# Output products of a gated recurrence regrouped by kind, and five stores awaited one stage later

## What was changed

In the recurrence's output the loop over the chunks, which held four products with the states and two with the scores, becomes two loops: for a pair of heads all 32 products with the states, then all 16 with the scores. Only the first product of a bank starts it (`start`), the others add. In the first stage the five last stores of the spectra (four of one part, and the context's) count on a semaphore of their own, `f_late`, and the stage's end waits for the other 14 only. VectorE waits for the five in the second stage, behind its first two subtractions, ahead of the third, which writes over what they read; the third stage's queue engine waits for them too, before it loads the spectra.

```diff
@@ project_and_recur, tensor
                 placed(pe, NS - 1, OUT_BANKS[ct][0] // 2)
+                outs = [m.ps[:, bank * 512:(bank + 1) * 512].rearrange("p (c v) -> p c v", v=DQ) for bank in OUT_BANKS[ct]]
                 for ch in range(LT):
-                    t = slice(ch * P, (ch + 1) * P)
-                    outs = [m.ps[:, bank * 512 + ch * DQ:bank * 512 + (ch + 1) * DQ] for bank in OUT_BANKS[ct]]
                     for dd in range(2):
                         for hh in range(2):
                             r = slice(hh * DQ, (hh + 1) * DQ)
-                            nc.tensor.matmul(outs[hh], m.qe[r, 2 * dd + ct, t], m.S[dd][r, ct, ch], start=(dd == 0),
-                                             stop=False, skip_group_check=True)
-                    for hh in range(2):
-                        h = 2 * ct + hh
-                        last = nc.tensor.matmul(outs[hh], m.att[:, ct, hh, ch, :], m.hi[:, ch, h * DQ:(h + 1) * DQ],
+                            nc.tensor.matmul(outs[hh][:, ch], m.qe[r, 2 * dd + ct, ch * P:(ch + 1) * P], m.S[dd][r, ct, ch],
+                                             start=(ch == 0 and dd == 0), stop=False, skip_group_check=True)
+                for hh in range(2):
+                    h = 2 * ct + hh
+                    for ch in range(LT):
+                        last = nc.tensor.matmul(outs[hh][:, ch], m.att[:, ct, hh, ch, :], m.hi[:, ch, h * DQ:(h + 1) * DQ],
                                                 start=False, stop=True, skip_group_check=True)
                 last.then_inc(s["out_done"], 1)
@@ project_and_recur, vector
             t.then_wait(dve, nc.vector.tensor_tensor(t2, b22, t1, ALU.subtract))
+            dve.wait_ge(m.f_late, 16 * 5)
             t.done(nc.vector.tensor_tensor(t3, b22, b12, ALU.subtract))
@@ attention, sync
             sp.wait_ge(m.z_late, 32)
+            sp.wait_ge(m.f_late, 16 * 5)
@@ modulate_filter_norm, sync
-                        sp.dma_start(f[:, part, g, ft], m.folded[ft][part][g]).then_inc(s["stored"], 16)
+                        sp.dma_start(f[:, part, g, ft], m.folded[ft][part][g]).then_inc(m.f_late if ft and part else s["stored"], 16)
             wait_taken(sp, PAIRS.index(("ctx", 0, 0)))
-            sp.dma_start(m.spectra_dram[:, 8192:], m.f_ctx.rearrange("p n c -> p (n c)")).then_inc(s["stored"], 16)
-            sp.wait_ge(s["stored"], 16 * 19)
+            sp.dma_start(m.spectra_dram[:, 8192:], m.f_ctx.rearrange("p n c -> p (n c)")).then_inc(m.f_late, 16)
+            sp.wait_ge(s["stored"], 16 * 14)
             sp.wait_ge(s["next_w"], 16)
...
```

More of the change, by code:

```diff
@@ L2951, in build @@
         m.z_late = ctx.enter_context(nc.semaphore("z_late"))
+        m.f_late = ctx.enter_context(nc.semaphore("f_late"))
         m.sw_sems = {n: ctx.enter_context(nc.semaphore(n)) for n in
@@ L2958, in build @@
             attention(nc, m, l)
-            m.used.append(m.z_late.num)
+            m.used += [m.z_late.num, m.f_late.num]
             mix_and_norm(nc, m, l)
```

## The computation

```python
def _gla_chunk_scan(q, k, v, logf, s0):
    ...
    def step(state, blk):
        qc, kc, vc, gc = blk
        b = jnp.cumsum(gc, axis=2)
        o_inter = jnp.einsum('nhtk,nhkv->nhtv', qc * jnp.exp(b), state)
        rel = jnp.where(lower, b[:, :, :, None, :] - b[:, :, None, :, :], -jnp.inf)
        att = jnp.einsum('nhtk,nhtsk,nhsk->nhts', qc, jnp.exp(rel), kc)
        o = o_inter + jnp.einsum('nhts,nhsv->nhtv', att, vc)
        ...

def _trunk_layer(x, cond, p, layer_idx, ctx_k, ctx_v, s0):
    ...
    h = _rmsnorm(x, p['norm_g'][0]) * (1.0 + sc1) + sh1
    z = jnp.einsum('bld,de->ble', h, p['w_in'].astype(F32))
    ...
    o_hg, s_fin = _hgrn_mixer(hq, hff, hfb, hi, hg, p['lb'], s0.astype(F32), p['hgrn_norm_g'])
    ...
    filt_f = _hyena_filters(L, p['hy_filt_w1'], p['hy_filt_b1'], p['hy_filt_w2'], p['hy_filt_b2'],
                            p['hy_filt_w3'], p['hy_filt_freq'])
    o_hy = _hyena_mixer(hy, filt_f, p['hy_skip'], p['hy_conv_w'], p['hy_conv_b'])
    mix = jnp.concatenate([o_hg, o_da, o_hy], axis=-1) @ p['w_out'].astype(F32)
    ...
```

## Baseline

| what | value |
| --- | --- |
| median of 3 runs | 3931.76 us (3926.28 to 3934.05) |
| profiled execution, its own time | 3934.05 us |
| its span | 3932.3 us |
| TensorE matmul busy (PE) | 3660.4 us, 93% |
| TensorE weight loads (PEld) | 3040.5 us, 77% |
| VectorE busy (DVE) | 1592.0 us, 40% |
| ScalarE busy (ACT) | 1182.0 us, 30% |
| GpSimd busy (POOL) | 323.1 us, 8% |
| mean granted TensorE clock, whole span | 0.957 |
| mean granted TensorE clock, 443 to 474 us (first layer's output products) | 0.61 |

### Its profile

How to read it: one execution, slowest core, us unless ns; L and a number is a source line. 1 busy time by engine, 2 the same in 40 slices (tenths; PEclk the granted TensorE clock), 3 DMA queues, 4 the chain that set the end, 5 groups by cost and what they waited for, 6 DMA issues and landing times. The chain is left out here.

```text
span 3932.3 us, 56701 instructions
## 1 busy us (share of the span) xinstructions
PE 3660.4 (93%) x23934; PEld 3040.5 (77%) x23934; DVE 1592.0 (40%) x2796; ACT 1182.0 (30%) x3036; POOL 323.1 (8%) x204
## 2 busy tenths in 40 slices
PE   8999999988959999999899999999798799999995
PEld 3678876666459999999737888766664699999995
DVE  5457446876341111111154493578753411111112
ACT  3453215862121111111144441168612211111112
POOL 2210040000000000000023001400000000000000
PEclk9999899989979999999999998999899799999998
DMA  9411222012257777777483213020132677777774
GB/s 334 164 62 44 83 72 88 1 58 98 86 195 275 276 278 279 278 278 275 161 323 123 70 48 109 31 88 1 58 116 105 221 275 274 275 274 275 275 274 160
DMA packets 321763, 664.37 MB, mean 169 GB/s; under 512 B 20126, under 2 KB 57630, under 8 KB 318952
## 3 DMA queue, kind: packets, MB, share of 16 engines
q1 hardware_dynamic: 308552, 613.57, 42.9%
q0 software_dynamic: 9216, 33.56, 3.6%
q10 hardware_dynamic: 3744, 13.63, 0.9%
HBM read 589.40 MB, written 71.32 MB: 168 GB/s over the span
## 5 line engine op out<-in xcount | busy, mean ns | idle before, releaser
L2491 PE MATMUL ps<-arena 128*128 128x144 f32 x8192 | 1016.1, 288 | 6.7 <-DVE arena L2709 6.7
L2491 PEld LDWEIGHTS ps<-arena 128*128 128x128 f32 x8192 | 1009.2, 191 | 14.6 <-DVE arena L2709 14.6
L437 PE MATMUL ps<-arena 128*128 128x288 f32 x2240 | 554.5, 412 | 9.6 <-PEq L91 9.6
L437 PEld LDWEIGHTS ps<-arena 128*128 128x128 f32 x2240 | 432.0, 193 | 129.1 <-issue 10.1
L2515 PE MATMUL ps<-arena 128*128 128x144 f32 x4096 | 507.1, 287 | 0.0
L2515 PEld LDWEIGHTS ps<-arena 128*128 128x128 f32 x4096 | 503.6, 190 | 0.0
L2720 DVE TENSOR_TENSOR arena<-arena,ps 128x144 f32<-128x144 f32 x256 | 77.9, 304 | 921.3 <-ACT arena L2597 921.3
L2597 ACT ACTIVATE arena<-ps 128x144 f32<-128x144 f32 x256 | 74.3, 290 | 987.6 <-PE ps L2491 987.6
L2709 DVE TENSOR_SCALAR arena<-ps,mod 128x128 f32<-128x128 f32 x248 | 84.5, 402 | 448.6 <-PE ps L2469 448.6
L396 PE MATMUL ps<-arena 128*128 128x256 f32 x1152 | 258.2, 383 | 0.0
L2604 ACT ACTIVATE arena<-ps,mod 128x128 f32<-128x128 f32 (+1 forms) x512 | 136.1, 317 | 386.5 <-PE ps L2515 386.5
(11 more groups left out here) (360 smaller groups left out, 3756.2 us busy)
## 6 DMA issues: line engine op xcount, KB each, us to landing
arena<-in_w_gate SPq DMA_DIRECT2D x64, 2048.0 KB, 8.0
arena<-in_w_up SPq DMA_DIRECT2D x64, 2048.0 KB, 14.0
arena<-in_w_down SPq DMA_DIRECT2D x64, 2048.0 KB, 12.3
arena<-in_w_mod SPq DMA_DIRECT2D x24, 2048.0 KB, 14.0
arena<-in_w_in SPq DMA_DIRECT2D x28, 1024.0 KB, 5.1
arena<-in_dft_units SPq DMA_DIRECT2D x26, 512.0 KB, 9.5
arena<-x_rows SPq DMA_DIRECT2D x22, 512.0 KB, 6.3
token_forms<-arena SPq DMA_DIRECT2D x8, 1152.0 KB, 4.7
```

Of the source, the lines that this page charges most:

```text
L437: last = nc.tensor.matmul(m.ps[:, at:at + CH], w[:, k, :], h[:, k, c * CH:(c + 1) * CH], start=(k == 0 and step in (0, 1, 3)), stop=(k == ...
L2491: last = nc.tensor.matmul(m.ps[:, at:at + CAP], m.wbuf[:, 2 * h + which, k, q * P:(q + 1) * P], m.xe[:, e % 2, k, :], start=(k == 0), stop ...
```

## A guess before measuring

TensorE was taken to bound both places, the recurrence's output and the boundary after the filter stage. Savings of 10 us and 6 us made 16 us, from 3932 to 3916 us, range 3898 to 3924.

## On the chip

Faster: a run takes 1.2% less time than it did.

The changed kernel takes 3885.5 us (median of 4, 3884.2 to 3888.6) against 3932.9 us for the kernel before: a ratio of 0.9883, 95% interval 0.9866 to 0.9900. The clock granted over the whole span was 0.968 or 0.969 in all four executions of the changed kernel, and 0.956 to 0.960 in nine executions of the kernel before.

A forecast was written before the change was run, and what follows sets the result against it.

The forecast's parts named there:

- a change of kind costs about 0.15 us: Recurrence's output: each switch between the two kinds of product costs TensorE about 0.15 us; 28 fewer per layer give 4.2 us.
- The output's 5 us per layer: Recurrence's output: fewer changes of kind, and somewhat more if the clock falls at the same moment; 10 us for both layers.
- up to 8 us more per layer: Recurrence's output: if denser products keep the clock at its upper level, up to 8 us more per layer go; not summed.
- 3.6 and 2.3 us come back at the stage's start: End of the filter stage: gaps of 4.1 and 2.8 us shrink to about 0.5 for the barrier, 6 us together.
- its new wait cost nothing: VectorE behind two subtractions, some 7 us after the stage's start: stores have long landed, so the wait costs nothing.
- The way to the other side: Output's long 64-row run lowers the clock, costing the projection about 5 us per layer; with a reload stall, 3936 us.
- the clock stayed up where the stage began earlier: Behind the filter stage's boundary: a shorter gap may keep the clock up; no size given, not counted.

## Looking back

### Why the prediction was wrong in its size: the clock's return was not in its sum

The main cause of the 47 us is TensorE's clock in the recurrence's output. Products with the states use 64 rows of the array, those with the scores 128, and each change from one shape to the other sets the next product back by about 0.15 us. Before, such a change came with every run of four loads (two products with the scores, or four with the states, which load in pairs); in the first layer, 4.7 us into this stream, the granted clock fell from 1.00 to 0.51 and stayed there to its end. In long runs of one shape it stays at 1.00, and the output takes 14.7 us in place of 29.2 in each layer: 10.3 of these 14.5 us are the clock, 4.2 the changes of shape themselves.

- **That a change of kind costs about 0.15 us was right.** With every product in the 64-row shape and the old order kept, a run of four loads took 0.44 us to the next one's start; with mixed shapes and the same full clock it took 0.59. The Trainium skill, page TensorEngine Tiling (Array Packing), Key Properties, says that changing the tiling mode drains TensorE. The trace agrees in that each change costs time, 0.15 us; whether a drain takes it, no row shows.
- **The output's 5 us per layer is the term that failed.** It took for granted that the clock falls at the same moment as before, and priced the gaps at that clock. It measured 14.5 us. Of these, the gaps at full speed are 28 x 0.15 = 4.2 us; the other 10.3 us are the clock (all 32 runs at the full-speed pace of 0.59 us would have taken 18.9 us, not 29.2). The forecast did name the case that happened, "up to 8 us more per layer" if the denser products keep the clock up, but as an extra outside its sum. With it the sum would have come to 3900 us, just inside its range; the 8 us were too few as well, for beyond its 5 us the output gave 9.5 us more per layer, and the stretch behind it 3.3.
- **What hung on the low clock behind the output was left out.** The context's products and the first products of the projection began at half speed too (the context's eight loads took 1.83 us, and 0.97 after). From the context's products to the next transposes TensorE took 43.1 us before and 39.8 after: 3.3 us per layer. Output and what follows it make 2 x (14.5 + 3.3) = 35.6 us in the two layers. With the regrouping alone the kernel took 3895.0 us, 40 us less than before.
- **The earlier start of the stage is not what kept the clock up.** With the regrouping alone the old wait stood (VectorE idle for 2.4 and 2.8 us at the stage's start), and the output ran at 1.00 in both layers. With the stores awaited late and the products as before, the stage began earlier too, and the clock still fell in both layers, 5.5 us after the output's start in the first and 9.5 us in the second. With runs of two chunks, 16 in place of 32 per layer, it did not fall in either layer, and the output took 16.4 us; in a single run the kernel was 34 us faster. So most of the gain comes with half of the regrouping. The page TensorE: Matmul & The Clock Gate of the Trainium skill, Part 1, says that a monitor sets the clock by how busy the array has recently been. The trace agrees in direction: the full clock went with the denser stream. TensorE's matmul busy time, 26.2 of 26.2 us while the clock was down, did not show the thinning; that of its weight loads did (4.19 of 4.70 us before the fall).
- **That 3.6 and 2.3 us come back at the stage's start was right.** VectorE's idle time there fell from 4.1 and 2.8 us to 0.4 in both layers, 6.1 us together, and its new wait cost nothing. The first layer's term rests on one trace: in three further kernels with the old wait the idle time there was 2.4, 2.9 and 3.7 us, so the two layers together give 4.5 to 6.2. With the late wait alone the kernel took 3922.0 us, a ratio of 0.9973 (0.9957 to 0.9988): a gain that is real, and not sized closer than 5 to 17 us.
- **The way to the other side did not happen.** It feared that a long run of 64-row products would lower the clock at once. The 64-row runs took 3.65 us each, as the 128-row runs did, at a clock of 1.00, and no wait of TensorE on the reloaded sums shows behind them.

What stays open: of the 49 us between the two traces' spans, 35.6 + 6.1 are placed above, and 1.2 more come from the projection's first products in the second layer (139.05 to 137.81 us). The transposes and products right behind those gave 1.5: 15.0 us at a granted clock of 0.89 before, 13.5 at 1.00 after. They took 13.5 us with the late wait alone too, and 14.9 at 0.89 with the regrouping alone, so here, in one trace of each kernel, the clock stayed up where the stage began earlier, which the forecast named and did not count. The remaining 5 us lie scattered over stretches that the change does not touch; the second layer's attention, for one (from the first to the last start of its products with the keys), took 224.4 us before and 221.2 after, and 222.8 and 222.7 in the two kernels that make one part of the change alone. No cause for them was tested.

### What to carry to other kernels

Where small matmuls of two tile shapes alternate, put them in runs of one shape, even runs of eight small products: each change of shape costs 0.15 us here, and a stream full of such gaps can lose the clock, which costs more than the gaps. A matmul engine that is busy all the time is no sign of full speed; look at the granted clock stage by stage, and when a change makes a low-clock stretch denser, put the clock's return into the sum, as a case of its own with its price from rows at the upper level. A queue's wait at a stage's end is worth moving to the first instruction that overwrites what the transfer reads.

### What the runs showed of the hardware that was not expected

The clock did not follow the changes of shape in proportion. With a change of shape every four loads it fell after 4.7 to 9.5 us; with one every eight loads it held for the whole 16.4 us. The streams that kept the clock took 14.4 to 16.4 us, those that lost it 26.0 to 29.3, by when the fall came: the one that lost it 9.5 us in took the 26.0. Products of 64 rows in the two halves of the array's rows cost half of a 128-row product: 64 load records and 32 took the same 3.65 us.
